# Logit matmuls of a block: four separate pairs, or one run of eight

## The edit

The four calls `lg(k, 0)` to `lg(k, 3)`, spread over four places of a block, become one call `lg(k)` that issues all eight matmuls. The two key tiles of a key head lie in one pair of PSUM banks, in columns 0 to 255 and 256 to 511 of each bank, so two pairs of banks are taken where there were four; a pair comes free with the exponential of its second tile. The semaphore of the logits goes up twice a block, not four times, and ScalarE waits for it once per key head. The matmul that sums the squares of the first norm (`n1`) is issued ahead of the logits and no longer behind the first pair. Order and number of ScalarE's instructions stay.

```diff
-            def lg(k, q):
-                T = Tk(k)
-                kv, ti = divmod(q, 2)
-                if q == 0:
-                    e.wait_ge(S("d_qts"), k + 1)
-                    e.wait_ge(S("a_kts"), k + 3)
-                ks, Tb = (prev(k), 128) if ti == 0 else (slot(k), T)
-                pp = ring2(("lg", k, q), "a_ex", 4 * k + q + 1)
-                for par in range(2):
-                    r0 = 64 * par
-                    o = pp[0:Tb, par, 0:256].rearrange("p (a t) -> p a t", t=128)[:, :, 0:T]
-                    i = e.matmul(o, lhsT=kTs[ks][r0:r0 + 64, kv, 0:Tb], rhs=qTs[r0:r0 + 64, 2 * kv:2 * kv + 2, 0:T], start=True, stop=True)
-                i.then_inc(S("p_lg"), 1)
+            def lg(k):
+                T = Tk(k)
+                e.wait_ge(S("d_qts"), k + 1)
+                e.wait_ge(S("a_kts"), k + 3)
+                for kv in range(2):
+                    pp = ring2(("lg", k, kv), "a_ex", 4 * k + 2 * kv + 2)
+                    for ti in range(2):
+                        ks, Tb = (prev(k), 128) if ti == 0 else (slot(k), T)
+                        for par in range(2):
+                            r0 = 64 * par
+                            o = pp[0:Tb, par, 256 * ti:256 * ti + 256].rearrange("p (a t) -> p a t", t=128)[:, :, 0:T]
+                            i = e.matmul(o, lhsT=kTs[ks][r0:r0 + 64, kv, 0:Tb], rhs=qTs[r0:r0 + 64, 2 * kv:2 * kv + 2, 0:T], start=True, stop=True)
+                    i.then_inc(S("p_lg"), 1)
...
                     ffn(k, 7)
-                    lg(k, 0)
                     if k + 2 <= NBLK:
                         n1(ni(k + 2), 128)
+                    lg(k)
                     ffn(k, 8)
-                    lg(k, 1)
                     state(k)
                     ffn(k, 9)
-                    lg(k, 2)
                     num(k)
                     ffn(k, 10)
-                    lg(k, 3)
                 ffn(k, 11)
...
-                e.wait_ge(S("p_lg"), 4 * k + q + 1)
+                if ti == 0:
+                    e.wait_ge(S("p_lg"), 2 * k + kv + 1)
...
-                pp = pairs[place[("lg", k, q)]][0:Tb, :, 0:256].rearrange("p b (a t) -> p b a t", t=128)[:, :, :, 0:T]
+                pp = pairs[place[("lg", k, kv)]][0:Tb, :, 256 * ti:256 * ti + 256].rearrange("p b (a t) -> p b a t", t=128)[:, :, :, 0:T]
```

## The computation

```python
h = rmsnorm(x, g_norm1) * (1 + sc1) + sh1
z = h @ w_in                      # mq mk mv mo mi mf aq ak av
aq, ak = rmsnorm(aq, g_q), rmsnorm(ak, g_k)
# chunk-band attention, own chunk + 2 chunks back, 8 q heads on 2 kv heads, 64 dims
logits = einsum('bntkgd,bnskd->bnkgts', qb, kb) * A_DIM ** -0.5
logits = logits - slopes * dist   # ALiBi, then the band mask and the sinks
p = exp(logits - mx)
probs = p / (sum(p) + exp(sink - mx))
attn = einsum('bnkgts,bnskd->bntkgd', probs, vb)
mix = concat([h_m, attn]) @ w_out # h_m: the mLSTM heads
x = x + ga1 * mix
u = square(relu((rmsnorm(x, g_norm2) * (1 + sc2) + sh2) @ w_up))
x = x + ga2 * (u @ w_down)
```

## The kernel as it stood

| | |
|---|---|
| time, median of 3 runs | 1851.38 us |
| lowest and highest of the runs | 1847.43 and 2135.89 us |
| span of the profiled execution, slowest core | 1847.6 us |
| spans of the eight cores | 1839.0 to 1847.6 us |
| PE busy | 1692.1 us, 92% |
| DVE busy | 971.5 us, 53% |
| ACT busy | 817.6 us, 44% |
| share of PE in the chain that ended last | 78% |
| mean granted TensorE clock, core 2 | 0.968 |

### One profiled run, no edit

The page is one execution under the profiler, slowest core; times in us unless marked ns, Lnnn a source line. Parts: engine busy times, 40 slices in busy tenths (PEclk is TensorE's granted clock), DMA queues, the critical chain, the costliest instruction groups (busy, mean ns, idle before and its releaser), DMA issues.

```text
span 1847.6 us, 38417 instructions; the slowest of 8 cores (1839.0 to 1847.6 us)
## 1 busy us (share of the span) xinstructions
PE 1692.1 (92%) x13446; PEld 981.6 (53%) x13649; DVE 971.5 (53%) x2637; ACT 817.6 (44%) x1532; POOL 96.5 (5%) x180
## 2 busy tenths in 40 slices
PE   1689968787999999999999999999999999999997
PEld 0345535665555555555555555555555555555443
DVE  4267565765555565555555555555555555543210
ACT  4568534544543354345434543454345433442210
POOL 2110011100000000000000000000000000000000
PEclk9999987788999999999999999999999999999998
DMA  9899685896223422342234223422342234224543
GB/s 193 187 204 219 152 140 178 156 223 194 104 107 128 169 103 103 127 165 103 102 128 164 101 106 127 165 103 103 127 170 104 104 126 160 92 92 143 183 154 122
DMA packets 49545, 260.09 MB, mean 141 GB/s; under 512 B 5712, under 2 KB 9712, under 8 KB 25680
## 3 DMA queue, kind: packets, MB, share of 16 engines
q1 hardware_dynamic: 25872, 172.79, 26.9%
q0 software_dynamic: 23488, 84.84, 20.4%
HBM read 260.99 MB, written 34.48 MB: 160 GB/s over the span
## 4 chain that ended last, share of the span: by engine, by line
PE 78%; DMA 7%; DVE 5%; issue 4%; ACT 4%; POOL 1%; DVEq 0%; ACTq 0%; POOLq 0%; SPq 0%
PE psp L461 22%; PE psp L483 22%; PE psp L235 13%; PE psp L317 6%; PE psp L445 6%; DMA sb_h2T<-w_ada 2%; DMA wdn_s<-sb_fs 2%; DMA wdn_s<-sb_uT 2%; ACT sb_uT L615 1%; PE psp L413 1%; PE psp L435 1%; PE psp L425 1%; DVE sb_hT L948 1%; ACT sb_PmA L615 1%; ACT sb_Eo L615 1%
## 5 line engine op out<-in xcount | busy, mean ns | idle before, releaser
L461 PE MATMUL psp<-sb_h2T,sb_fs 128*128 128x512 bf16 x1972 | 463.7, 380 | 7.3 <-DMA sb_fs<-wup_s 3.0
L483 PE MATMUL psp<-sb_uT,sb_fs 128*128 128x512 bf16 x1975 | 461.0, 379 | 4.0 <-issue 0.2
L461 PEld LDWEIGHTS psp<-sb_h2T,sb_fs 128*128 128x128 bf16 x2048 | 193.2, 98 | 204.0 <-issue 5.4
L483 PEld LDWEIGHTS psp<-sb_uT,sb_fs 128*128 128x128 bf16 x2048 | 193.4, 98 | 201.2
L615 ACT ACTIVATE sb_uT<-psp 128x512 bf16<-128x512 f32 x288 | 172.1, 597 | 248.8 <-PE psp L461 235.6
L953 DVE SCALAR_TENSOR_TENSOR sb_xr<-psp,sb_modT,sb_xr 128x128 f32<-128x128 f32 (+1 forms) x320 | 119.9, 425 | 276.5 <-PE psp L445 148.7
L235 PE MATMUL psp<-sb_win,sb_hT 128*128 128x512 bf16 (+3 forms) x1018 | 230.6, 367 | 3.7 <-issue 1.4
L943 DVE TENSOR_TENSOR sb_uT<-sb_uT 128x512 bf16<-128x512 bf16 x256 | 108.2, 423 | 212.8 <-ACT sb_uT L615 212.5
L235 PEld LDWEIGHTS psp<-sb_win,sb_hT 128*128 128x128 bf16 (+1 forms) x1056 | 105.3, 101 | 107.3 <-issue 11.3
L615 ACT ACTIVATE sb_sq<-sb_xr 128x1024 f32<-128x1024 f32 x48 | 99.0, 2062 | 117.1 <-DVE sb_rs L963 90.1
L317 PE MATMUL psp<-sb_hT,sb_win 128*128 128x128 bf16 (+1 forms) x2112 | 128.1, 219 | 0.7 <-DVE sb_G L943 0.5
(11 more groups left out here) (214 smaller groups left out, 1765.3 us busy)
## 6 DMA issues: line engine op xcount, KB each, us to landing
sb_fs<-wup_s SPq DMA_DIRECT2D x64, 1024.0 KB, 4.8
sb_fs<-wdn_s SPq DMA_DIRECT2D x64, 1024.0 KB, 5.1
sb_xr<-xp SPq DMA_DIRECT2D x8, 2048.0 KB, 13.9
sb_xb<-xmb SPq DMA_DIRECT2D x32, 512.0 KB, 6.5
ym<-sb_xr POOLq DMA_DIRECT2D x64, 256.0 KB, 4.4
sb_xr<-xm POOLq DMA_DIRECT2D x12, 1024.0 KB, 7.4
sb_fs<-w_ada POOLq DMA_DIRECT2D x24, 256.0 KB, 21.6
sb_h2T<-w_ada POOLq DMA_DIRECT2D x24, 256.0 KB, 27.1
```

Of the source, the lines that this page charges most:

```text
L461: i = e.matmul(pb, lhsT=fs[q % 2][:, kc, (s % 4) * 128:(s % 4 + 1) * 128], rhs=h2T[u % 2][:, kc, :], start=(kc == 0), stop=(kc == KC - 1))
L483: i = e.matmul(pb, lhsT=w[:, j, :], rhs=uT[:, j, :], start=(j == 0), stop=(j == 31))
```

## Measured

The kernel now needs 0.6% less time.

The changed kernel takes 1838.58 us (median of 4 runs) against 1851.1 us beside it; the ratio is 0.994 with a 95% interval of 0.9924 to 0.9957, so 8 to 14 us faster. The forecast was 1848.5 us in 1837 to 1858: right in direction and inside the range, with a gain of 3 us where 12 were measured. It lies only 1.6 us above the lower end of that range. In some executions the cores of one die show a lower granted clock and take over 100 us longer (2135.89 us of the kernel before, 1984.54 of the changed one); the ratios, and the times in the table of the experiments, leave those out.

A forecast was written before the change was run, and what follows sets the result against it. The prediction took TensorE, busy 92% of the span, as the bound. Savings of 5.6 us in 13 blocks, less losses of 2.1 in 14 and about 1 in the first six, gave -3 us: 1848.5 us, range 1837 to 1858.

The forecast's parts named there:

- TensorE is the bound and a pair costs 0.30 us where its columns need 0.108: Main loop: TensorE holds 92% of the span; a logit pair costs 0.30 us, 1.20 us a block for four.
- one run costs 0.62 to 0.93 us and saves 0.27 to 0.58 a block: Logits in one run: entry 0.09 us, three pairs at 0.11 to 0.21 each, a last one of 0.21.
- the down blocks keep their saving and the up blocks (FFN up projections) give theirs back: Main loop: 13 down blocks save 0.43 us each; 14 up blocks lose 0.15 each, as ReLU, exponential and numerator come later.
- The named wait: Up blocks: the numerator already waits 0.26 us for banks freed by the second logit exponential, which would come 0.32 to 0.63 later.
- the first six blocks lose about 1 us, as the key projection must await the fourth exponential: First six blocks, already waiting for ScalarE: the next key projection waits about 0.4 us each; about 1 us lost in all.
- The sum: Whole kernel: -5.6 us from 13 blocks, +2.1 from 14, about +1 from six; -3 us, so 1848.5 us.

## Looking back

### Why the prediction was right in direction and range, and short in size

**The main cause.** The kernel got 8 to 14 us faster, and most of that comes from TensorE changing less often between two forms of matmul. The eight logit matmuls of a block work on half the rows of TensorE's array, the matmuls around them on all rows. Each change from full to half rows costs about 0.09 us, the way back 0.10, and a float32 matmul that comes straight behind half rows another 0.10. Four places made this 0.9 us a block, one place 0.2. In the 12 down blocks between block 6 and block 32 the saving reached the end: 0.73 us each, 8.8 of the 9.0 us by which that stretch got shorter (1207.1 to 1198.2 us). A down block is one whose FFN groups are down projections. Two changed kernels show the cause: with the eight matmuls in two runs, banks and semaphores as in the changed kernel, a down block took 45.44 us, between 45.22 (one run) and 45.95 (four places); with full-row matmuls left in the four places it took 45.45 us, though they stream twice the columns. What the cost consists of, an array that must drain or a weight load that can't go ahead, was not separated.

**That TensorE is the bound and a pair costs 0.30 us where its columns need 0.108**: right, 0.31 in a down block.

**That one run costs 0.62 to 0.93 us and saves 0.27 to 0.58 a block**: this is the step that made the forecast short, a term of the sum that was too small. The run itself took 0.55 us and 0.09 of entry, 0.64, which lies in the stated range; but the sum went by its middle, 0.77, because it left open whether the pairs in one run would stream, and they do. And it put the norm's matmul at nothing, which lost 0.10 us in its old place straight behind a half-row pair; moved ahead, it lost none, and with it put back behind the logits each block took 0.09 us more. Four pairs and the norm took 1.56 us before and 0.86 after. The saving was 0.70 us a block, the down block got 0.73 shorter, and the forecast had 0.43.

**That the down blocks keep their saving and the up blocks (FFN up projections) give theirs back**: right in its mechanism. The up blocks changed from 46.27 to 46.19 us, forecast +0.15: the numerator came 0.24 us later, where 0.32 to 0.63 had been forecast, and the fourth pair's 0.31 behind it went away. The named wait was the one: the numerator needs banks that the second exponential frees, that exponential stands behind a ReLU and 1.35 us of gate functions, and the wait grew from 0.26 to 0.81 us. With the exponential put ahead of the gate functions the wait vanished. But the up block then fell only to 45.98 us, since the key projection began to wait for the fourth exponential and the gates behind it gained only 0.15 us: that wait is the first of a row, not the only one.

**That the first six blocks lose about 1 us, as the key projection must await the fourth exponential**: this missed. The new waits came, 7.4 us on the slowest core, but they took the place of others: the wait of the forget gate's matmul behind it fell from 13.2 to 6.8 us, the waits ahead of the logits from 11.6 to 7.8 us. Blocks 1 to 4, which repeat from core to core, took 123.6 to 124.6 us before and 122.8 to 123.2 after, about 0.7 us less. (Of the 11.6 us that the forecast put down to ScalarE, ScalarE ended 6.8; VectorE ended 4.3.) Blocks 0 and 5 scatter by 2.6 and 5.0 us and stay open.

**The sum**: 13 x 0.73 and next to nothing from the up blocks gives 9 to 10 us where the forecast had 13 x 0.43 - 2.1 - 1 = 2.5 and called it 3. Measured were 12.5 us between the medians, with 8 to 14 by the interval. In the traces 9.0 of them stand in blocks 6 to 32, 0.7 in blocks 1 to 4 and 0.7 behind block 32. Some 2 us are left, which the runs don't explain; the stages ahead of block 6 differ by more than that from core to core. That 1838.58 fell inside 1837 to 1858, by 1.6 us, owes something to the width of the range: the losses forecast for the up blocks and the first six did not come.

### What to carry to other kernels

Count how often TensorE changes between full-row and half-row matmuls, not how many small matmuls there are: gather the half-row ones in one run, and put no float32 matmul straight behind it (here it took 0.32 us there and 0.22 behind full rows). Then ask for each kind of block who waits next: what came free was worth all of itself (0.73 us) in the blocks without a ReLU ahead of the numerator, and 0.08 us where TensorE waited for ScalarE. Where blocks repeat, compare the distance between two starts of one instruction; here that resolved 0.05 us under a scatter of several us in the whole time.

### What the runs showed of the hardware

Half-row matmuls side by side can lose to full-row ones that stream twice the columns: 0.31 us for a pair of 256 columns in half rows between full-row work, 0.22 us for the same two one after another on all rows.
The weight loads differ at the same places: with full rows in the four places, the load of a logit matmul started 0.21 us ahead of it; a half-row load behind full rows, and a full-row load behind half rows, started in the same instant as the matmul. The Trainium skill, page "TensorE: Matmul & The Clock Gate", section "Step-by-step: what each phase is for", says that TensorE pulls weight loads ahead of running matmuls if the row groups don't conflict or the load goes to the background buffer. The loads between full-row matmuls agree with it; at a change of form the load was not pulled ahead, though at the change to half rows the load path had stood idle for 0.42 us.
